# Modulation columns by TensorE at the opening, host-tiled weights, and x tiles 1 to 3 on the weights' queue

**Profile.** How to read it: one execution, slowest core, us unless ns; L and a number is a source line. 1 busy time by engine, 2 the same in 40 slices (tenths; PEclk the granted TensorE clock), 3 DMA queues, 4 the chain that set the end, 5 groups by cost and what they waited for, 6 DMA issues and landing times.

```text
span 2178.9 us, 30918 instructions; the slowest of 8 cores (2172.4 to 2178.9 us)
## 1 busy us (share of the span) xinstructions
PE 2046.6 (94%) x9833; PEld 950.2 (44%) x10032; DVE 1139.6 (52%) x1637; ACT 1042.2 (48%) x1783; POOL 273.8 (13%) x270
## 2 busy tenths in 40 slices
PE   1889999999989999999998999999999899999995
PEld 0444444444434444444444444444444344444442
DVE  4466765877468500651047776666756661045203
ACT  2678996222376511452137899722227552133211
POOL 4002131111000010001120112211100001100110
PEclk9999999999999999999999999999999899999998
DMA  9507025886624787687750422285751467769772
GB/s 160 146 1 59 1 21 94 111 115 97 155 39 83 112 77 78 116 181 77 72 97 40 40 21 20 59 110 76 96 155 20 94 110 74 73 112 197 78 78 77
DMA packets 274666, 186.40 MB, mean 86 GB/s; under 512 B 219856, under 2 KB 262992, under 8 KB 267984
## 3 DMA queue, kind: packets, MB, share of 16 engines
q0 software_dynamic: 265360, 123.91, 48.5%
q1 hardware_dynamic: 9152, 60.50, 8.1%
HBM read 283.12 MB, written 25.17 MB: 141 GB/s over the span
## 4 chain that ended last, share of the span: by engine, by line
PE 83%; DVE 5%; DMA 4%; ACT 3%; issue 3%; POOL 0%; DVEq 0%; ACTq 0%; SPq 0%; POOLq 0%
PE ps L682 20%; PE ps L671 19%; PE ps L636 15%; PE ps L612 5%; PE ps L546 5%; PE ps L651 5%; PE ps L597 5%; PE ps L536 3%; PE ps L660 3%; DMA ring<-w_in 2%; PE ps L512 2%; ACT H L811 1%; DMA ring<-w_ff 1%; DVE xr L1184 1%; DVE Y L1090 1%
## 5 line engine op out<-in xcount | busy, mean ns | idle before, releaser
L671 PE MATMUL ps<-H,ring 128*128 128x512 bf16 x2006 | 452.5, 385 | 24.7 <-ACT H L811 21.1
L682 PE MATMUL ps<-M,ring 128*128 128x512 bf16 x2007 | 449.3, 379 | 2.3
L863 ACT ACTIVATE X<-ps,bias_sb 128x512 bf16<-128x512 f32 (+3 forms) x640 | 366.2, 628 | 36.5 <-PE ps L597 16.0
L636 PE MATMUL ps<-H,ring 128*128 128x512 bf16 x1506 | 360.0, 379 | 2.1 <-ACT Y L953 0.5
L671 PEld LDWEIGHTS ps<-H,ring 128*128 128x128 bf16 x2048 | 202.4, 99 | 272.5 <-issue 37.8
L682 PEld LDWEIGHTS ps<-M,ring 128*128 128x128 bf16 x2048 | 200.4, 98 | 241.7
L953 ACT ACTIVATE Y<-ps 128x512 f32<-128x512 f32 x192 | 114.0, 597 | 312.2 <-PE ps L636 312.2
L1333 DVE TENSOR_TENSOR M<-bias_sb 128x512 bf16<-128x512 f32 x128 | 88.4, 691 | 320.7 <-ACT bias_sb L974 320.5
L818 ACT ACTIVATE Y<-ps 128x512 f32<-128x512 f32 x112 | 66.4, 593 | 378.9 <-PE ps L682 371.3
L612 PE MATMUL ps<-X,M 128*128 128x512 bf16 (+3 forms) x634 | 219.8, 347 | 14.3 <-ACT X L863 8.5
L636 PEld LDWEIGHTS ps<-H,ring 128*128 128x128 bf16 x1536 | 150.1, 98 | 181.7 <-issue 1.0
(11 more groups left out here) (130 smaller groups left out, 2166.1 us busy)
## 6 DMA issues: line engine op xcount, KB each, us to landing
ring<-w_ff POOLq DMA_DIRECT2D x64, 1024.0 KB, 10.9
X<-w_ada POOLq DMA_DIRECT2D x20, 1024.0 KB, 8.6
ring<-w_in POOLq DMA_DIRECT2D x64, 256.0 KB, 8.3
xmix<-M SPq DMA_DIRECT2D x4, 2048.0 KB, 11.0
xff<-X SPq DMA_DIRECT2D x4, 2048.0 KB, 6.8
X<-xmix SPq DMA_DIRECT2D x4, 2048.0 KB, 12.9
ring<-w_in POOLq DMA_DIRECT2D x6, 1024.0 KB, 22.4
X<-xT SPq DMA_DIRECT2D x4, 1024.0 KB, 12.2
```

The costliest lines, as they stand in the source:

```text
L636: mm = e.matmul(out[:], lhsT=k8(s)[:, k, b * 128:(b + 1) * 128], rhs=H[:, t, k, :], start=k == 0, stop=k == KD - 1)
L671: mm = e.matmul(out[:], lhsT=k8(s)[:, k, cc * 128:(cc + 1) * 128], rhs=H[:, hf * 2 + tl, k, :], start=k == 0, stop=k == KD - 1)
L682: mm = e.matmul(out[:], lhsT=k32(s)[:, kc, :], rhs=aT(kc, tl), start=kc == 0, stop=kc == 31)
L863: e.activation(out=PT[:, n % 8, off:TT], in_=ps[n % 3][:, off:TT], func=AF.Exp, bias=bias_sb[:, g, h, j:j + 1], scale=0.125).then_inc(bank ...
```

**Timings so far.**

| what | value |
|---|---|
| time, median of 3 (lowest to highest) | 2183.5 us (2183.03 to 2184.18) |
| time of the profiled execution | 2180.42 us |
| its span, slowest core (all cores) | 2178.9 us (2172.4 to 2178.9) |
| PE busy | 2046.6 us, 94% |
| DVE busy | 1139.6 us, 52% |
| ACT busy | 1042.2 us, 48% |
| POOL busy | 273.8 us, 13% |
| DMA packets, all and under 512 B | 274666 and 219856 |
| share of the chain that ended last: PE | 83% |
| share of that chain: DMA of w_in into the ring | 2% |
| PE busy from 0 to 20 us, and from 20 to 52.6 us | 4.29 us and 0.00 us |
| DMA share from 20 to 52.6 us | 1.09 |
| median landing of a load: w_in tile in one piece, w_ff tile, w_ada tile (1 MB each) | 22.4, 10.9 and 8.6 us |

**Task.**

```python
def hybrid_layer(x, c, w_ada, b_ada, g_mix_pre, ...):
    mod = jax.nn.silu(c) @ w_ada + b_ada
    shift_m, scale_m, gate_m, shift_f, scale_f, gate_f = jnp.split(mod, 6, axis=-1)
    h = rmsnorm(x, g_mix_pre) * (1.0 + scale_m[:, None]) + shift_m[:, None]
    z = h @ w_in          # q, k, v, forget logits, pool, conv and gate columns
    ...                   # attention, pooling and convolution branches, each through rows of w_branch
    y = merged @ w_out
    x = x + gate_m[:, None] * rmsnorm(y, g_mix_post)
    h2 = rmsnorm(x, g_ff_pre) * (1.0 + scale_f[:, None]) + shift_f[:, None]
    y2 = jnp.square(jax.nn.relu(h2 @ w_ff1)) @ w_ff2
    return x + gate_f[:, None] * rmsnorm(y2, g_ff_post)
```

**Change tried.** Three things change. The 16 first columns are made by TensorE: the host lays the first four w_ada tiles out with the contraction on partitions, each column is a matmul chain of 8 with one moving column (silu of c, one element per partition and chunk), and VectorE adds the bias out of PSUM. Every ring tile is laid out by the host as 128 rows of 4096 elements and is loaded by one DMA. The first loads are put in another order: the w_ada loads are issued when the small c has landed and no longer wait for x tile 0; x tile 1 stands on GpSimd's queue between the k and the q weights, and x tiles 2 and 3 stand behind them and are issued when the columns are made.

```diff
+            def start_columns(n):
+                out, full = open_bank(("m", n), 1 + n)
+                if n == 0:
+                    e.wait_ge(sc_ready.sem, sc_ready[0])
+                if n < 3:
+                    e.wait_ge(mod_in[n].sem, mod_in[n][n])
+                for jj in range(4):
+                    if n == 3:
+                        e.wait_ge(last_start_in[jj].sem, last_start_in[jj][0])
+                    for k in range(KD):
+                        mm = e.matmul(out[:, jj:jj + 1], lhsT=mod_slot(n)[:, jj, k * 128:(k + 1) * 128],
+                                      rhs=scT[:, k:k + 1], start=k == 0, stop=k == KD - 1)
+                mm.then_inc(full, 1)
...
             x_stats(0, "p1", 0)
+            for n in range(4):
+                start_columns(n)
             stretch(-1, range(U_QKV[0], U_END))
...
+            def start_modulation(n):
+                _, g = MODS[n]
+                key = ("m", n)
+                e.wait_ge(*banks.filled(key))
...
+                e.tensor_tensor(out=mod_sb[:, 0, 4 * g:4 * g + 4], in0=ps[banks.at(key)][:, 0:4],
+                                in1=vec_sb[:, 0, V_BADA + 4 * g:V_BADA + 4 * g + 4], op=ALU.add).then_inc(
+                    banks.release(key), 1)
...
             for n in range(4):
-                for jj in range(4):
-                    modulation(n, jj)
-            e.wait_ge(mod_ready.sem, mod_ready[0, 0])
+                start_modulation(n)
+            e.wait_ge(mod_ready.sem, mod_ready[0, 1])
+            e.wait_ge(*banks.released(("m", 3)))
...
+        def first_x(e, t):
+            for half in range(2):
+                k0 = half * 4
+                e.dma_start(out=x_of(0, "p1", t)[:, k0:k0 + 4, :], in_=xT_d[t, :, k0:k0 + 4, :]).then_inc(
+                    x_start[t][half].sem, x_start[t][half].mark(0, 16))
...
-                for dst, src in pieces(key, s):
-                    e.dma_start(out=dst, in_=src).then_inc(ring_in[s].sem, ring_in[s].mark(n, 16))
+                e.dma_start(out=ring[:, s, :], in_=w_tiles_d[key[1], tile_no(key)]).then_inc(
+                    ring_in[s].sem, ring_in[s].mark(n, 16))
...
-            e.wait_ge(x_start[0][0].sem, x_start[0][0][0])
+            e.wait_ge(c_in.sem, c_in[0])
             for n in range(4):
                 mod_weights(n)
-            for _ in range(3):
-                next_weights()
+            next_weights()
+            next_weights()
+            first_x(e, 1)
+            next_weights()
             e.memset(wpool_bf[:], 0.0).then_inc(wzero_ready.sem, wzero_ready.mark(0))
             value_ones(0)
             query_zeros(0)
+
+            e.wait_ge(*banks.filled(("m", 3)))
+            first_x(e, 2)
+            first_x(e, 3)
...
-            e.dma_start(out=c_row[0], in_=c_d.broadcast_to([128, D])).then_inc(c_in.sem, c_in.mark(0, 16))
+            e.dma_start(out=cT_sb[:], in_=cT_d[:, :]).then_inc(c_in.sem, c_in.mark(0, 16))
+            first_x(e, 0)
...
-            first_x(0)
...
-            for t, what in ((1, "v"), (2, "k"), (3, "q")):
-                n = RING_NO[what, 0]
-                e.wait_ge(ring_in[n % RING].sem, ring_in[n % RING][n])
-                if t == 2:
-
-                    e.wait_ge(column_ready.sem, column_ready[3, 3])
-                first_x(t)
...
+def _tile(w):
+    return w.reshape(-1, 128, w.shape[1]).transpose(1, 0, 2).reshape(128, -1)
```

More of the change, by code:

```diff
@@ L252, with tile_no @@
 RING_ORDER = ring_order()
+TILES = 31
+def tile_no(key):
+    return {"v": 0, "k": 1, "q": 2, "p2": 3, "p4": 5, "p5": 13, "f2": 15, "f3": 23}[key[0]] + (
+        key[-1] if len(key) > 2 else 0)
 RING_NO = {key: n for n, key in enumerate(RING_ORDER)}
@@ L259, in build_nc @@
     c_d = nc.dram_tensor("c", [1, D], F32, kind="ExternalInput").ap()
+    cT_d = nc.dram_tensor("cT", [128, KD], F32, kind="ExternalInput").ap()
     vecs_d = nc.dram_tensor("vecs", [DEPTH, 128, NV], F32, kind="ExternalInput").ap()
@@ L262, in build_nc @@
     w_ada_d = nc.dram_tensor("w_ada", [DEPTH, 12, 128, 4, D], F32, kind="ExternalInput").ap()
-    w_in_d = nc.dram_tensor("w_in", [DEPTH, D, IN_COLS], F32, kind="ExternalInput").ap()
+    w_ada0_d = nc.dram_tensor("w_ada0", [4, 128, 4, D], F32, kind="ExternalInput").ap()
+    w_tiles_d = nc.dram_tensor("w_tiles", [DEPTH, TILES, 128, 4096], F32, kind="ExternalInput").ap()
+    w_f_d = nc.dram_tensor("w_f", [DEPTH, 128, KD, 8], F32, kind="ExternalInput").ap()
     w_pool_d = nc.dram_tensor("w_pool", [DEPTH, 4, 64, 64], F32, kind="ExternalInput").ap()
[L265 to L268, removed]
     out_d = nc.dram_tensor("outT", [D, S], F32, kind="ExternalOutput").ap()
@@ L296, in build_nc @@
         eps_t = sb("eps_t", [128, 1], F32)
+        cT_sb = sb("cT_sb", [128, KD], F32)
+        scT = sb("scT", [128, KD], BF16)
         sp_t = sb("sp_t", [128, 32], F32)
@@ L361, in x_of @@
             return xsl[:, t % 2, :, :]
-        c_row = (H[:, 3, 0:4, :].rearrange("p k t -> p (k t)").bitcast(F32), view(X, 0, 4 * K1, F32))
-        sc_row = (H[:, 3, 4:6, :].rearrange("p k t -> p (k t)"), view(X, 4 * K1, 2 * K1, BF16))
+        c_row = view(X, 0, 4 * K1, F32)
+        sc_row = view(X, 4 * K1, 2 * K1, BF16)
         def mod_slot(n):
@@ L934, in silu_c @@
             def silu_c(n):
-                at = min(n, 1)
                 e.wait_ge(c_in.sem, c_in[n])
-                e.activation(out=sc_row[at], in_=c_row[at], func=AF.Silu).then_inc(sc_ready.sem, sc_ready.mark(n))
+                e.activation(out=scT[:] if n == 0 else sc_row, in_=cT_sb[:] if n == 0 else c_row,
+                             func=AF.Silu).then_inc(sc_ready.sem, sc_ready.mark(n))
             def gates(l, c):
@@ L1028, in modulation @@
                 ml, dl, vl = mod_sb[:, l, :], der[:, l, :], vec_sb[:, l, :]
-                stage = 0 if n < 4 else 1 if n < first_of[1] else 2
                 if jj == 0:
[L1031 to L1037, removed]
+                    if n in first_of:
+                        e.wait_ge(sc_ready.sem, sc_ready[1 + first_of.index(n)])
+                        e.wait_ge(vec_in[l].sem, vec_in[l][0])
+                    e.wait_ge(mod_in[n % 4].sem, mod_in[n % 4][n])
                 w = mod_slot(n)[:, jj, :]
-                e.scalar_tensor_tensor(out=w, in0=w, scalar=1.0, in1=sc_row[min(stage, 1)], op0=ALU.mult, op1=ALU.mult,
+                e.scalar_tensor_tensor(out=w, in0=w, scalar=1.0, in1=sc_row, op0=ALU.mult, op1=ALU.mult,
                                        accum_out=ml[:, j:j + 1]).then_inc(column_ready.sem, column_ready.mark((n, jj)))
@@ L1060, in modulation @@
                         mod_ready.sem, mod_ready.mark((l, q)))
+            def start_modulation(n):
+                _, g = MODS[n]
+                key = ("m", n)
+                e.wait_ge(*banks.filled(key))
+                if n == 0:
+                    e.wait_ge(vec_in[0].sem, vec_in[0][0])
+                e.tensor_tensor(out=mod_sb[:, 0, 4 * g:4 * g + 4], in0=ps[banks.at(key)][:, 0:4],
+                                in1=vec_sb[:, 0, V_BADA + 4 * g:V_BADA + 4 * g + 4], op=ALU.add).then_inc(
+                    banks.release(key), 1)
+                if n == 1:
+                    e.wait_ge(*banks.released(("m", 0)))
+                    e.wait_ge(*banks.released(key))
+                    e.scalar_tensor_tensor(out=der[:, 0, 0:8], in0=mod_sb[:, 0, 8:16], scalar=1.0,
+                                           in1=vec_sb[:, 0, V_GMPRE:V_GMPRE + 8], op0=ALU.add, op1=ALU.mult).then_inc(
+                        mod_ready.sem, mod_ready.mark((0, 1)))
             products = [None, None]
@@ L1386, in last_group @@
                         "f3": lambda: ("y2", l, key[2], key[3], 1)}[what]()
[L1388 to L1411, removed]
             def next_weights():
@@ L1423, in next_weights @@
                         e.wait_ge(*banks.filled(("f", l - 1, 3)))
-                    e.dma_start(out=wf_bf[:], in_=w_in_d[l].rearrange("(k p) n -> p k n", p=128)[:, :, C_F:C_F + 8]
-                                ).then_inc(wf_in.sem, wf_in.mark(l, 16))
-                for dst, src in pieces(key, s):
-                    e.dma_start(out=dst, in_=src).then_inc(ring_in[s].sem, ring_in[s].mark(n, 16))
+                    e.dma_start(out=wf_bf[:], in_=w_f_d[l]).then_inc(wf_in.sem, wf_in.mark(l, 16))
+                e.dma_start(out=ring[:, s, :], in_=w_tiles_d[key[1], tile_no(key)]).then_inc(
+                    ring_in[s].sem, ring_in[s].mark(n, 16))
             def mod_weights(n):
@@ L1438, in mod_weights @@
                     for jj in range(4):
-                        e.dma_start(out=mod_slot(n)[:, jj, :], in_=w_ada_d[l, g, :, jj, :]).then_inc(
+                        e.dma_start(out=mod_slot(n)[:, jj, :], in_=w_ada0_d[n, :, jj, :]).then_inc(
                             last_start_in[jj].sem, last_start_in[jj].mark(0, 16))
                     return
-                e.dma_start(out=mod_slot(n), in_=w_ada_d[l, g]).then_inc(mod_in[n % 4].sem, mod_in[n % 4].mark(n, 16))
```

(25 more changed lines are left out.)

**Forecast.** It took the opening's load queue, through the v tile's landing, to set when projections start, with TensorE nearly always busy afterwards. v 9 to 10 us earlier, 0.5 us added for later waits: 2183.5 - 10 = 2173.5 us, range 2168 to 2180.

**After the run.** New time over old: 0.9959, so close to no change.

The changed kernel takes 0.9959 of the time of the kernel before (95% interval 0.9943 to 0.9974), which is 9 us less (2183.5 x 0.0041). The undisturbed executions lay between 2171.3 and 2178.7 us; the plain median of all nine, 2178.18 us, also holds executions in which the cores of one die ran at a lower clock, so the ratio is used throughout. The profiled execution took 2172.34 us.

What follows compares the result with a forecast made beforehand.

Steps and rivals of the forecast that it cites:

- loads flow from about 3.5 us ... the v tile then lands near 43 us: Opening loads: x0 7, four w_ada tiles 25, v 6.3 us; v lands 9 to 10 us earlier than 52.65 us.
- The k tile held TensorE until 65.9 us: Opening before the change: TensorE waited for k until 65.9 us, and the sums of x1 ran at 70.85 us.
- each ahead of use: Loads behind v: k lands near 49, x1 56, q 63, x2 70, x3 77 us, each before it is needed.
- v's units take 13 us: Opening projections on TensorE after the change: v takes 13 us and two k units 3.5 us.
- x1's sums, forecast at about 61 us: TensorE's sums of x tile 1, behind v and two k units, run at about 61 us; before, at 70.85 us.
- x2 near 70 us: Opening loads after the change: x tile 2 lands near 70 us, ahead of its use.
- The rest takes the 42.5 us that it took before: From x1's sums to attention: 42.5 us as before, so attention starts near 103 us.
- worth nothing by itself: Opening columns moved from VectorE to TensorE: no gain alone, since VectorE's are done before v lands; the queue decides.
- The feared loss, slow x on GpSimd's queue: x2 and x3 together at half of 155 GB/s: x3 lands near 118 us, attention some 9 us later, kernel 2192 us.
- The 0.5 us for later waits on weights: Allowance in the forecast: 0.5 us added for the few later waits on weights.
- The size, 9 us measured against 10: Whole kernel: a gain of 10 us, from 2183.5 to 2173.5 us.

**Why the prediction was right in the time and wrong in its main step.**

The time was forecast at 2173.5 us, and 2183.5 x 0.9959 gives 2174.5.

**The cause.** In the kernel before, x tile 1 was loaded beside the k tile and x tile 2 beside the q tile, out of two queues, and the weights came in short rows. TensorE waited for both weight tiles: 3.2 us for k and 2.7 us for q in the mean over cores. It did not wait for x1. On core 4 of the kernel before (TensorE's k and q units, x1's sums, and ScalarE's last squares of x1, with the idle time before a row in brackets):

```profile
65.59 5.30 PE L536 MATMUL ps<-H,ring 128*128 128x512 bf16 x16 [3.60 <-DMA ring<-w_in]
70.72 1.89 PE L482 MATMUL ps<-sqx,ones_bf 128*128 128x512 bf16 x8
78.30 7.07 PE L536 MATMUL ps<-H,ring 128*128 128x512 bf16 x32 [1.86 <-DMA ring<-w_in]
...
67.58 1.14 ACT L748 ACTIVATE sqx<-X 128x512 bf16<-128x512 f32 x2
```

The squares are done at 68.7 us, 2 us before TensorE comes to the sums (0.3 to 2.4 us before on the eight cores). The change puts v, k, x1, q, x2 and x3 into one queue in the order of use, with long rows. v starts 3.9 us earlier (47.1 against 51.0 in the mean), the wait for k is gone (9.9 us from the start of v to the k units in place of 13.1), and x1 still lands in time, so that the root of its sums comes 7.1 us earlier (63.4 against 70.5) and attention 6.8 us (106.0 against 112.8). The wait for q is gone too, but its 2.7 us are not gained: TensorE now waits 3.3 us for the modulation of tile 1 where it waited about 1, and then runs 5 to 13 pairs of matmuls at half its clock.

What the experiments show of it: with x tiles 1 to 3 alone put back on SyncE's queue, v still started at 46.9 us, but x1 took 18.6 us beside the long rows of k and q, TensorE waited 4.9 us in the mean for its squares, the root moved back to 69.2 and attention to 112.7 us, and the time was 0.9997 of before. So v's earlier start is worth nothing while x1 comes late. The order alone in the kernel before brought attention to 110.7 us, at a ratio (0.9995) that can't be told from nothing. With the layout alone put back attention came at 108.1 us, so 4.7 of the 6.8 us stay without the long rows. With the columns back on VectorE and w_ada behind x0 the time was 0.9962 of before (0.9947 to 0.9976), the same as with the whole change. The order is needed, and the rest adds to it.

**The failed step: "loads flow from about 3.5 us ... the v tile then lands near 43 us".** It credited the early issue of w_ada with most of the gain, by adding tiles at 7 us for x and 6.3 for casts to an earlier start (the terms 3.5, 7, 25 and 6.3 add up to 41.8, not quite the 43 stated). v started at 47.1 us on the mean core, 4 us late. With w_ada issued behind x0 again v started at 47.2: the early issue is worth nothing. While w_ada waited, x0 was already using the engines, so issuing it earlier made the two share one bandwidth: the second w_ada tile came 0.9 us sooner and x0's second half 5 us later. The miss stands ahead of v: by the sum the second w_ada tile lands at 23 us, and on the slowest core it came at 27.2. The Trainium skill, in the page "DMA: Bandwidth & Descriptors", section "Issuing engines are not separate DMA queues", says that loads of all queues run on the same 16 engines and interleave; this case's 47.2 against 47.1 us agrees. The sum also took no account of the slow first microseconds: 18 and 126 GB/s in the first two slices of 3 us. How much of the 4 us they hold isn't shown.

**Where v's 3.9 us came from.** With the old layout alone put back v started 1.6 us later. With the late w_ada the kernel with VectorE's columns, which carries the 512 KB broadcast of c ahead of x0, started v 1.3 us later than the one with TensorE's columns and without the broadcast (48.5 against 47.2). TensorE waited for the v tile on six of its eight cores, and the other two started first, so I put the 1.3 us down to the broadcast's bytes; that is argued and not measured apart. About 1 us is left unexplained. Part of it can be the small load of vectors (60 KB), which stood ahead of x0 and now stands behind it; no run has it apart.

**"The k tile held TensorE until 65.9 us" and "each ahead of use" were right,** and they are the better half of the prediction: k, q and x2 came in time, and the waits for k and q are gone. But the sum then let v's units take 13 us, which is their time before with the wait for k in it; without it they took 9.9. These 3 us made up for most of v's 4, so that x1's sums, forecast at about 61 us (43, 13 and 3.5 add up to 59.5), began at 60.4 and ended at 63.1. That date came out by luck. "x2 near 70 us" held (70.4).

**"The rest takes the 42.5 us that it took before" was short by 3 us,** and this is where attention's date went wrong (106.0 us in place of 103). From the start of x1's sums to attention the mean core took 44.3 us before; the 42.5 are those of core 0. It took 45.5 after, 1 us of it since the sums now follow x1's squares closely.

**Columns on TensorE, "worth nothing by itself", was right, with a condition that I missed.** Before, they were done ahead of v, and with the late w_ada it makes 1.3 us whether they are on VectorE or not, broadcast included, though then they are the last to come on two of the eight cores. With the early issue of w_ada they are needed: with VectorE's columns and the early issue v started at 55.6 us. So the early issue made the cost that the TensorE columns then removed.

**The feared loss, slow x on GpSimd's queue, did not come:** x moved there at 300 to 336 GB/s.

**The size, 9 us measured against 10, came out closer than its parts.** In the profiled executions the opening gained 6.8 us on the mean core in place of 9.5. The 0.5 us for later waits on weights did not come at all: TensorE's one later wait for the ring (1.0 to 1.4 us on three cores) vanished, yet from attention to the end both kernels take 2062.7 us. The measured 9 us are those of the slowest core. In the two profiled executions its span is 3.4 us above the mean before (2178.9 against 2175.5) and 1.7 above after (2170.4 against 2168.7), but this difference is chance: over the executions behind the ratios the slowest core ends 4.2 us above the mean in the changed kernel, and 4.1 and 4.2 us in the kernel before on the experiments' two chips (medians). The profiled execution of the kernel before was also 3 us faster than its median. So 6.8 us are seen in the opening of one execution each; that the opening holds all 9 isn't shown, and the interval reaches from 5.7 to 12.4 us.

**What to carry to other kernels.**

Where the DMA engines are full, issuing a load earlier gains nothing (47.2 against 47.1 us here): only bytes taken out and the order in which the rest lands count. The transfer on which the longest wait stands is only the first: follow the in-order programs to the next landings that they need (here k, then x1, then q), and place them in one queue in the order of use. Two loads side by side out of two queues both come late, or one of them does: here TensorE waited 3.2 us for k with short rows, and 4.9 us for x1 with long ones. When a sum reuses a duration from before, take the waits out of it that the change removes. Before moving work to a faster engine, ask whether another part of the same change has made the slower one late.

**What the runs showed of the hardware.**

- **Casting loads fit a rate that goes by bytes read.** They ran at 147 to 184 GB/s written and float32 loads at up to 336 GB/s; a w_ada tile read at 316 GB/s.
- **The other queue got less beside longer rows.** With the k tile in rows of 2 KB and next in its queue as x1 was issued on the other, they landed 13 and 14 us later. With k in rows of 16 KB, k landed in 6.4 us and x1 took 18.6, while k and most of q landed. The Trainium skill, in the page "DMA: Bandwidth & Descriptors", section "Queues, rings and completion order", states that each engine takes turns between queues packet by packet; the uneven shares agree with that, but no run here varied the packets alone.
- **A broadcast is dear at the start.** With w_ada behind x0, x0's first half was in at 11.1 us in the mean over cores with the 512 KB broadcast of c ahead of it and at 8.6 us without. That is 2.5 us, where 0.5 MB at 316 GB/s is 1.7 us by estimate. In the kernel before it was in at 12.9 us, with the broadcast and the load of vectors ahead of it.
- **A short wait can cost TensorE's clock.** After the wait of 3.4 us that ended at 78.04 us, the changed kernel ran its next 12 pairs of matmuls at 0.45 us each and then fell to 0.24, the pace of 1.2 and of 2.4 GHz; the windows below (us, busy times, granted clock, DMA share, GB/s) show a mean granted clock of 0.84 and 0.81 there. At 0.21 us more for each pair that is 2.5 us, nearly as much as the wait. All eight cores of the changed kernel did so, for 5 to 13 pairs; none did after the waits of 0.8 to 1.6 us at this place in the kernel before. With w_ada behind x0 and about the same wait, four of eight cores kept the full pace. The windows of the changed kernel:

```profile
70.00:80.00 10.00, 6.58 (x31) 2.72 (x30) 7.28 (x18) 9.69 (x17) 3.50 (x1) 0.84 0.90 251
80.00:90.00 10.00, 10.00 (x63) 4.51 (x62) 2.45 (x5) 3.21 (x6) 0.00 (x0) 0.81 0.01 2
```
